# The depthwise convolution of a decoder layer laid out by four phases of the token index

**Profile.** The page is one execution under the profiler, slowest core; times in us unless marked ns, Lnnn a source line. Parts: engine busy times, 40 slices in busy tenths (PEclk is TensorE's granted clock), DMA queues, the critical chain, the costliest instruction groups (busy, mean ns, idle before and its releaser), DMA issues.

```text
span 1511.8 us, 30020 instructions; the slowest of 8 cores (1483.6 to 1511.8 us)
## 1 busy us (share of the span) xinstructions
PE 1271.5 (84%) x11060; PEld 699.4 (46%) x11060; DVE 882.0 (58%) x1640; ACT 474.4 (31%) x839; POOL 435.0 (29%) x622
## 2 busy tenths in 40 slices
PE   3667688767558888999789997898999999999994
PEld 2336544455335433545554544444445445444442
DVE  6664386627436778786114798866332343335776
ACT  3336333222223577246544001223104104203231
POOL 3449166554888820000000000000000361002333
PEclk9889999889879989999889999999999999999998
DMA  9745532268995311255882451002313104103122
GB/s 247 171 106 150 176 96 96 92 199 276 250 258 207 68 41 28 57 150 196 229 223 42 106 162 54 28 1 56 56 25 60 29 4 81 28 1 84 56 80 74
DMA packets 67196, 164.25 MB, mean 109 GB/s; under 512 B 15199, under 2 KB 40991, under 8 KB 58701
## 3 DMA queue, kind: packets, MB, share of 16 engines
q1 hardware_dynamic: 59565, 113.86, 24.5%
q0 software_dynamic: 4752, 34.83, 12.8%
q10 hardware_dynamic: 2736, 13.63, 2.6%
HBM read 159.86 MB, written 38.72 MB: 131 GB/s over the span
## 4 chain that ended last, share of the span: by engine, by line
PE 57%; DVE 17%; issue 8%; DMA 8%; ACT 6%; SPq 3%; DVEq 1%; POOL 0%; ACTq 0%; POOLq 0%
PE PS L1260 19%; PE PS L1278 16%; PE PS L1269 7%; PE PS L1467 4%; PE PS L1292 3%; DMA WSL<-winsc 2%; PE PS L1342 2%; DMA HJ<-hbsc 2%; DMA X<-sgsc 2%; PE PS L1317 1%; SPq L853 1%; ACT L1524 1%; DVE R L2274 1%; ACT CVN L1524 1%; DVE ST L2257 1%
## 5 line engine op out<-in xcount | busy, mean ns | idle before, releaser
L1278 PE MATMUL PS<-WSL,H 128*128 128x512 bf16 x1088 | 237.6, 381 | 9.4 <-DVE H L2232 9.4
L1065 POOL DMA_DIRECT2D WSL<-wall x25 | 14.0, 560 | 687.0 <-PE PS L1278 253.0
L1524 ACT ACTIVATE H<-PS,VECS 128x432 bf16<-128x432 f32 (+1 forms) x160 | 98.3, 622 | 307.5 <-PE PS L1260 307.5
L1269 PE MATMUL PS<-XB,WSL 128*128 128x440 bf16 (+1 forms) x800 | 165.5, 363 | 34.1 <-ACT G L1524 11.9
L1278 PEld LDWEIGHTS PS<-WSL,H 128*128 128x128 bf16 x1088 | 106.5, 98 | 139.5 <-issue 13.3
L2308 DVE TENSOR_TENSOR R<-PS,R 128x512 f32<-128x512 f32 x136 | 94.0, 691 | 118.4 <-PE PS L1278 118.4
L2232 DVE TENSOR_TENSOR H<-H 128x432 bf16<-128x432 bf16 (+1 forms) x160 | 73.1, 468 | 128.2 <-ACT H L1524 127.7
L1260 PE MATMUL PS<-X,WSL 128*128 128x432 bf16 (+1 forms) x640 | 126.3, 360 | 5.6 <-DVE X L2288 5.6
L1269 PEld LDWEIGHTS PS<-XB,WSL 128*128 128x128 bf16 x800 | 77.9, 99 | 112.3 <-issue 48.1
L1260 PE MATMUL PS<-X,WS 128*128 128x432 bf16 (+1 forms) x640 | 119.6, 347 | 0.0
L1269 PE MATMUL PS<-XB,W 128*128 128x440 bf16 (+1 forms) x480 | 100.0, 361 | 5.8 <-DVE GL L1994 5.7
(11 more groups left out here) (225 smaller groups left out, 2018.2 us busy)
## 6 DMA issues: line engine op xcount, KB each, us to landing
WSL<-wall POOLq DMA_DIRECT2D x25, 1024.0 KB, 9.5
WSL<-winsc ACTq DMA_DIRECT2D x11, 1024.0 KB, 8.3
X<-gsc SPq DMA_DIRECT2D x32, 303.0 KB, 6.4
XS<-xp SPq DMA_DIRECT2D x15, 512.0 KB, 10.9
R<-xp SPq DMA_DIRECT2D x15, 512.0 KB, 5.6
yp<-R SPq DMA_DIRECT2D x15, 512.0 KB, 2.6
X<-gsc SPq DMA_DIRECT2D x32, 220.0 KB, 7.1
WA<-winsc SPq DMA_DIRECT2D x5, 1024.0 KB, 5.7
```

The lines of the kernel that those rows point to most:

```text
L1269: ins = MM(shifts(b, t), lhsT=wm[:, kc, o4 * 128:(o4 + 1) * 128], rhs=x[:, kc], start=(kc == 0), stop=(kc == 7))
L1278: ins = MM(PS[:, b, :], lhsT=cols(act, 128 * r, 128)[:, kc, :], rhs=wm[:, kc, :], start=(kc == 0 and bias is None), stop=(kc == 7))
L1524: return ACT.activation(out=out, in_=in_, func=func, bias=bias, scale=scale)
```

**Old kernel.**

- time, median of 3 runs: 1510.45 us (1507.19 to 1511.19)
- the profiled execution's own time: 1512.86 us
- its span on the slowest core: 1511.8 us
- spans of the 8 cores: 1483.6 to 1511.8 us
- busy, share of the span: PE 84%, DVE 58%, ACT 31%, POOL 29%
- convolution stage, 362 to 487 us: first to last unit
- in it, column-tiled matmuls on the prompt's tokens: 59.5 + 14.3 us busy, 1024 + 256 of them
- in it, on the samples' tokens (128 columns): 13.7 us busy, 256 of them, among the others
- in it, TensorE waits for the load of state weights: 27.0 us in 5 waits
- in it, TensorE waits for the load of X4: 9.9 us in 2 waits
- DMA engines busy in 405 to 420 us: 1.00, 307 GB/s

**Computes.**

```python
def causal_depthwise_conv(hist, w, b):
    """hist: (N, K-1+L, C) with K-1 history rows; w: (K, C). Returns (N, L, C)."""
    out = lax.conv_general_dilated(hist, w[:, None, :], window_strides=(1,), padding='VALID',
                                   dimension_numbers=('NWC', 'WIO', 'NWC'), feature_group_count=1024)
    return out + b
# in trunk_layer, K = 31, 1024 channels:
glu = cg[..., :1024] * jax.nn.sigmoid(cg[..., 1024:])
hist = jnp.concatenate([conv_buf, glu], axis=1)       # prompt: zeros; sample: 30 rows of state
new_buf = hist[:, -30:]
cv = causal_depthwise_conv(hist, p['conv_w'], p['conv_b'])
cv = jax.nn.silu(layer_norm(cv, p['conv_ln_g'], p['conv_ln_b']))
pb = cv @ p['w_b_out'] + p['b_b_out']
```

**Change tried.** The gated inputs are written as four phases (token index modulo 4), and X4 holds each phase once: row block s of the 128 rows has phase s. A unit is now one phase's 512 outputs of a chunk, 9 (phases 0 and 1) or 8 (phases 2 and 3) groups of taps with a shifted column range each, and the fifth unit of a chunk computes the 128 sample outputs in four phases of 32. The meta tokens' convolution is left out, and their columns of CVN set to zero. The weight tables of the four phases differ in which row block holds which tap; they are moved from DRAM in blocks of partitions, 14 transfers per chunk. The samples' new inputs reach their buffer XSV in 16 small transfers. All of X4 is loaded in the stage ahead of the convolution.

```diff
+NPH = 516
+XPITCH = 520
+NTAP = 34
...
+TAP_ROW = [0, 9, 18, 26]
+TAP_MOVES = [(0, 0, 64, 64, 1, 0, 8), (0, 64, 128, 0, 0, 0, 8), (1, 0, 96, 32, 1, 0, 8), (1, 96, 128, 0, 0, 0, 8),
+             (2, 0, 128, 0, 0, 0, 8), (3, 0, 32, 96, 1, 0, 7), (3, 32, 128, 0, 0, 0, 8)]
+TAP_ZEROS = [(0, 0, 64), (8, 64, 128), (9, 0, 96), (17, 96, 128), (26, 0, 32)]
+XGROUPS = [(0,), (1,), (2, 3), (4, 5, 6, 7)]
...
-    gsc = K.dscr("gsc", [D, GPITCH], BF16)
-    sgsc = K.dscr("sgsc", [D, NSEQ * SROW], BF16)
+    gsc = K.dscr("gsc", [4, D, NPH], BF16)
...
-    X4 = K.sb("X4", [128, 2, 10852], BF16)
+    XSV = K.sb("XSV", [128, 32, 10 * NSEQ], BF16)
+    X4 = K.sb("X4", [128, 32, XPITCH], BF16)
+    TWB = K.sb("TWB", [128, 2, NTAP, 32], BF16)
...
+    def tap_slot(c):
+
+        if c < 6:
+            return WSL[:, c % 2, 0:3 * 32 * NTAP].rearrange("p (v m) -> p v m", m=96)
+        return view(X4, 8 * XPITCH * (c - 6), [(96, NTAP), (1, 96)])
+
+    def tap(c, v, jj):
+
+        return tap_slot(c)[:, v, 32 * jj:32 * jj + 32] if jj < 3 else TWB[:, c % 2, v, :]
...
-            if t == 0 and c == 0:
-                SP.wait_ge(*gz_out.last())
-            SP.dma_start(out=gsc[128 * c:128 * c + 128, GOFF + TOK0[t]:GOFF + TOK0[t] + npr],
-                         in_=GL[:, c, 0:npr]).then_inc(*gl_out[c].inc())
-            if t == LAST:
-                SP.dma_start(out=sgsc[128 * c:128 * c + 128, :],
-                             in_=GLUS[:, c, :, :].rearrange("p s r -> p (s r)")).then_inc(*gl_out[c].inc())
+            h0 = TOK0[t] // 4
+            SP.dma_start(out=gsc[:, 128 * c:128 * c + 128, h0:h0 + npr // 4].rearrange("s p h -> p s h"),
+                         in_=GL[:, c, 0:npr].rearrange("p (s h) -> p s h", s=4)).then_inc(*gl_out[c].inc())
...
-        def x4_load(c, part):
-
-            xv, xsv = x4(c)
-            if part == 0:
+        def x4_load(g):
+
+            for c in XGROUPS[g]:
                 SP.wait_ge(*AT["gl", LAST, c])
-            if c >= 2:
-                SP.wait_ge(*P_CV.at(0, 5 * (c - 2) + (1 if part == 0 else LAST)))
-            elif c == 0 and part == 0:
-                SP.wait_ge(*P_SI.at(1, 7))
-            o, n = (0, X4CUT) if part == 0 else (X4CUT, 2092 - X4CUT)
+                for s in range(4):
+                    SP.dma_start(out=X4[32 * s:32 * s + 32, 4 * c:4 * c + 4, 4:XPITCH],
+                                 in_=gsc[s, 128 * c:128 * c + 128, :].rearrange("(j c) t -> c j t", c=32)).then_inc(*x4_in[g].inc())
+            for c in XGROUPS[g]:
+                AT["x4", c] = x4_in[g].last()
+
+        def samples_move():
+
+            SP.wait_ge(*D_GLU.at(LAST, 7))
+            SP.wait_ge(*P_SI.at(1, 7))
             for s in range(4):
-                src = gsc[128 * c:128 * c + 128, s + o:s + o + n].rearrange("(j c) t -> c j t", c=32)
-                SP.dma_start(out=xv[s:128:4, :, o:o + n], in_=src).then_inc(*x4_in[part][c % 2].inc())
-                if part == 1:
-                    src = sgsc[128 * c:128 * c + 128, s:s + 621].rearrange("(j c) t -> c j t", c=32)
-                    SP.dma_start(out=xsv[s:128:4], in_=src).then_inc(*x4_in[part][c % 2].inc())
-            AT["x4", c, part] = x4_in[part][c % 2].last()
+                for jj in range(4):
+                    SP.dma_start(out=XSV[32 * s:32 * s + 32, jj:32:4, 8 * NSEQ:10 * NSEQ],
+                                 in_=GLS[32 * jj:32 * jj + 32, :, s, :]).then_inc(*gs_in.inc())
+            AT["gs"] = gs_in.last()
+
+        def taps_load(c, *free):
+
+            for f in free:
+                SP.wait_ge(*f)
+            place = ("s0", "s1")[c % 2]
+            base = 1024 * (c % 4)
+            full = cwsc[c // 4][:, base:base + 768].rearrange("p (g m) -> p g m", m=96)
+            rest = cwsc[c // 4][:, base + 768:base + 1024].rearrange("p (g m) -> p g m", m=32)
+            for s, p0, p1, q0, v0, g0, n in TAP_MOVES:
+                v = TAP_ROW[s] + v0
+                SP.dma_start(out=tap_slot(c)[p0:p1, v:v + n, :], in_=full[q0:q0 + p1 - p0, g0:g0 + n, :]).then_inc(*w_in[place].inc())
+                SP.dma_start(out=TWB[p0:p1, c % 2, v:v + n, :], in_=rest[q0:q0 + p1 - p0, g0:g0 + n, :]).then_inc(*w_in[place].inc())
+            AT["taps", c] = w_in[place].last()
...
+            if i == 0:
+                samples_move()
             if i == 2:
                 SP.wait_ge(*A_CST.at(0, 1))
                 ncs = ncv_s.rearrange("(s r) d -> s r d", r=HP)
                 for s_ in range(NSEQ):
                     SP.dma_start(out=ncs[s_, HP - TC:HP, :], in_=CSO[s_ * TC:(s_ + 1) * TC, 0, 0:D]).then_inc(*cv_out.inc())
-                SP.dma_start(out=ncv_p, in_=CSO[0:HP, 1, :]).then_inc(*cv_out.inc())
+                SP.dma_start(out=ncv_p, in_=CSO[2:HP + 2, 1, :]).then_inc(*cv_out.inc())
                 win_load(2, 0)
+                for g in range(4):
+                    x4_load(g)
             if i == 16:
-                load("s0", ("cw", 0), cwsc[0], P_U.at(0, 16 + 15), AT["cw", 0])
+                taps_load(0, P_U.at(0, 16 + 15), AT["cw", 0])
                 for t in (2, 3, 4):
                     us_store(t, 0)
-            if i in (6, 18):
-                x4_load(i // 18, 0)
-                x4_load(i // 18, 1)
-        load("s1", ("cw", 1), cwsc[1], P_U.at(0, 47), AT["cw", 1])
+        taps_load(1, P_U.at(0, 47))
...
-            if k % 5 in (1, LAST) and k < 30:
-                x4_load(k // 5 + 2, k % 5 // LAST)
+            if k % 5 == 4 and k < 30:
+                taps_load(k // 5 + 2, P_CV.at(0, k), AT["cw", 1])
...
-        for t in range(3):
-            scan_carry(t, 0)
-            scan_carry(t, 1)
+        scan_carry(1, 1)
+        scan_carry(2, 0)
+        scan_carry(2, 1)
         scan_carry(3, 0)
-        cast("s0", ("in", 8), P_CV.at(0, 19))
+        cast("s0", ("in", 8), P_CV.at(0, 24))
         scan_carry(3, 1)
         scan_carry(4, 0)
         cast("s2", ("bout", 1), P_SI.at(4, 7))
-        cast("s1", ("in", 9), P_CV.at(0, 39))
+        cast("s1", ("in", 9), P_CV.at(0, 29))
...
-        def conv(c, t):
-            nt = NT_OF[t]
-            ns, npr = new_tokens(t)
-            if t < 2:
-                PE.wait_ge(*AT["x4", c, t])
-            if t == 0:
-                if c % 4 == 0:
-                    PE.wait_ge(*AT["w", ("cw", c // 4)])
-            cw = PLACE["cw", c // 4].rearrange("p (n g m) -> p n g m", n=16, g=8)
-            xv, xsv = x4(c)
-            b = bank(("cv", 0, 5 * c + t))
-            for g in range(8):
-                for jj in range(4):
-                    op = slice(32 * jj, 32 * jj + 32)
-                    lhsT = cw[:, 4 * (c % 4) + jj, g, :]
-                    if t == LAST:
-                        rs = xsv[:, jj, :]
-                        rs = bass.AP(rs.tensor, rs.offset + 4 * g, [rs.ap[0], [SROW, NSEQ], [1, TC]])
-                        MM(PS[op, b, 0:ns].rearrange("p (s t) -> p s t", t=TC), lhsT=lhsT, rhs=rs,
-                           start=(g == 0), stop=False, skip_group_check=True, tile_position=(0, 32 * jj))
-                    ins = MM(PS[op, b, ns:nt], lhsT=lhsT, rhs=xv[:, jj, TOK0[t] + 4 * g:TOK0[t] + 4 * g + npr],
-                             start=(g == 0 and t < LAST), stop=(g == 7), skip_group_check=True,
-                             tile_position=(0, 32 * jj))
-            ins.then_inc(*P_CV.inc(0, 5 * c + t))
+        def conv(c, ph):
+
+            b = bank(("cv", 0, 5 * c + ph))
+            if ph == 0:
+                PE.wait_ge(*AT["x4", c])
+                PE.wait_ge(*AT["taps", c])
+                if c in (0, 1):
+                    PE.wait_ge(*D_SET.at(0, (S_T0, S_T1)[c]))
+                elif c >= 6:
+                    PE.wait_ge(*D_SET.at(0, (S_T6, S_T7)[c - 6]))
+            if c == 0 and ph == 4:
+                PE.wait_ge(*AT["hist"])
+                PE.wait_ge(*AT["gs"])
+            for s in (ph,) if ph < 4 else range(4):
+                a0 = 0 if s < 2 else 1
+                for a in range(a0, 9):
+                    for jj in range(4):
+                        op = slice(32 * jj, 32 * jj + 32)
+                        lhsT = tap(c, TAP_ROW[s] + a - a0, jj)
+                        if ph < 4:
+                            ins = MM(PS[op, b, :], lhsT=lhsT, rhs=X4[:, 4 * c + jj, a:a + 512], start=(a == a0), stop=(a == 8),
+                                     skip_group_check=True, tile_position=(0, 32 * jj))
+                        else:
+                            ins = MM(PS[op, b, 32 * s:32 * s + 32], lhsT=lhsT, rhs=XSV[:, 4 * c + jj, NSEQ * a:NSEQ * a + 2 * NSEQ],
+                                     start=(a == 0 and s == 0), stop=(a == 8), skip_group_check=True, tile_position=(0, 32 * jj))
+            ins.then_inc(*P_CV.inc(0, 5 * c + ph))
...
+            b = BANK["cv", 0, k]
+            if ph < 4:
+                act(CVN[:, c, NMETA + ph:TOK0[LAST]:4], PS[:, b, 0:436], AF.Identity, V("conv_b", c))
```

(116 more changed lines are left out.)

21 lines of the change are left out of this document (4 added, 17 removed).

**Estimate beforehand.** GpSimd's scans were taken to bound the convolution stage: 363 + 111 + 12 to 17 us put its end at 486 to 491 us, against 486 before. The forecast was 1509 us, range 1492 to 1524.

**After the run.** Run time went up by 2.4%.

The changed kernel took 1551.05 us (median; 1538.89 to 1570.66, 4 runs) against 1510.82 us (1507.19 to 1514.06), a ratio of 1.0245 with a 95% interval of 1.0201 to 1.0289, from which runs with one die at a lower clock are left out. It is slower by about 37 us. The forecast was 1509 us, range 1492 to 1524: the time lies outside it.

A forecast was written before the change was run, and what follows sets the result against it.

The forecast's parts named there:

- The waits that the change removes: Convolution stage: TensorE's 9.9 us waits for gated inputs should go, and part of its 27.0 us for state weights.
- TensorE's work: Convolution stage: 272 rounds of 512 columns take 62.5 us, 272 of 32 columns about 18 us, together 80 us.
- the way to a slow result: Convolution stage: 32-column rounds at 0.18 us make it TensorE's, 30 us more, about 1523 us; slower overall had 0.37.
- Earlier phases: Before the convolution: little gain by contiguous writes, and a cost for stores in 220-byte pieces; no size given.
- The scans as the limit: Convolution stage: GpSimd's back-to-back scans, 27.7 us each, 111 us in the sum, end last and set the stage's end.
- The later start of the scans: SyncE issues 16 sample moves ahead of its 16 small stores, so the scans start some 5 us after 357.77.
- TensorE's terms: Convolution stage: 80 us of rounds, 11 us state inputs, about 10 us remaining weight waits; TensorE alone some 15 us earlier.
- A stage's end at 486 to 491 us: Convolution stage: scans' start 363, plus 111 of scans, plus 12 to 17 to the end, against 486 before.

**Why the prediction was wrong.**

The main cause of the loss is DMA traffic that the change adds and that the forecast left out of its sum, in two places. First, each store of gated inputs now writes a channel's 880 bytes as four pieces of 220. With only this added to the kernel before, it took 1546.75 us, 1.9% (29 us) more. With only this taken back in the changed kernel, the ratio to before fell from 1.0245 to 1.0183, some 9 us; these two intervals overlap, but the first transpose of the gated inputs came at 291.5 us, where four kernels with the small pieces had it at 298.7 to 309.5. Second, TensorE waits for the convolution's weight tables, loaded for each chunk in four-fold copies. Without the loads for chunks 2 to 5, and with those of 6 and 7 early and without a quarter of their bytes, the stage fell from 137.4 to 122.3 us in the mean of the cores, against 125.4 before. With both taken away, and the sample moves placed later, the kernel took 1512.48 us, 0.998 of before. By stretches the loss is about 14 us up to the transposes (305.2 against 290.8), 9 us from there to the convolution, and 12 us in its stage. Each of the three taken back alone gave 9, 0 and 6 us; why they give so much more together isn't shown.

- **The waits that the change removes.** It was said that the 9.9 us for gated inputs would go and part of the 27.0 us for state weights. The first is gone and the second is 8.0 us. This step held, but TensorE's idle time in the stage did not fall (42.2 us before, 43.9 after, mean of the cores): other waits took the place.
- **TensorE's work.** It was put at 80 us, with 0.07 us for a round of four 32-column matmuls, and, as the way to a slow result, 0.18 us. The round takes 0.033 us, and all rounds together would take 68 us at the higher clock. But behind the longest wait for tables the granted clock was 0.50 (1.2 GHz), and in all some 50 of the 272 rounds of 512 columns took 0.42 us instead of 0.217. On the slowest core the convolution's matmuls were busy for 85 us. That 80 comes close is luck: a bound that was too high stood in for a clock that wasn't reckoned with. The slower way, by 0.18 us a round, wasn't the one that came true.
- **Earlier phases, the largest step that failed.** "The earlier phases gain little by contiguous writes, and pay for stores in 220-byte pieces" stood in the text without a price, and nothing for it was in the sum. It cost about 14 us in the changed kernel. No wait in the profile names these stores, though one lands after 6.5 us instead of 2.2. The cost comes by what shares the engines. Their share by that queue rose from 41.1% to 53.9% in the first 296 us, the state weights landed after 9.2 us instead of 5.7, and TensorE waited for loads there for 8.0 us instead of 2.8 (13.5 us in the kernel before with the small stores, 2.0 us in the changed one without them; means of the cores). These waits are less than the delay; how the rest of it comes about wasn't traced.
- **The weight tables, missing from the sum.** The prediction counted traffic saved and never traffic added. This term was taken as nothing. The tables were 2 MB in two loads, and are now about 8 MB, each chunk's 1 MB having to come between the end of chunk c and the start of chunk c + 2. TensorE waits 27.1 us for them on the slowest core, and 17 us more in places that the trace calls "issue"; that a part of this is of the same kind is likely but not shown. It isn't the number of issues: with 4 transfers for a chunk instead of 14 the stage was 137.6 us, unchanged. What fell when most of the loads were left out was above all idle time, from 43.9 to 31.5 us in the mean of the cores. How far bytes, pieces, and the place in SyncE's queue behind the H0S loads share the 15 us wasn't tried apart.
- **The scans as the limit.** It was said that GpSimd's scans run back to back for 111 us and set the end of the stage. They did before. In the changed kernel they didn't: a weight transfer in GpSimd's order waits for convolution unit 24 instead of 19, and stood there for 14.6 us on the slowest core. In the mean of the cores the two scans around it ended 36.7 us apart instead of 29.2, and 31.0 us with the tables' loads left out. A chain taken as fixed had a wait in it on the very stage that the change touches.
- **The later start of the scans, by some 5 us.** The first scan of tile 2 ended 13.7 us later in the mean of the cores (389.0 against 375.4), of which 7.9 are the first stretch. The remaining 5.8 agree with the estimate, and so does its reason: with the 16 sample moves behind the weight load that scan ended 11 us earlier after the transposes (79.3 instead of 90.3). But the convolution then started only 2.6 us earlier, as TensorE waited 11.5 us for its first weight tables. SyncE issues these behind the 16 moves and the 32 loads of X4, which together hold it for 34 to 37 us, in either order. The forecast had no term for that. No run took the loads of X4 away from there.
- **The sum itself.** TensorE's terms, 80, 11 and 10 us, make 101 of 125 us, which is 24 us less and not the 15 that were given. A stage's end at 486 to 491 us against 486 gives a time of 1510 to 1516 us, above the 1509 that was forecast. Neither slip is what put the forecast wrong.

The Trainium skill, "DMA: Bandwidth & Descriptors", section Specifications, asks for at least 512 B in a transfer for full rate, and says that below this the engine reads, modifies and writes. The trace agrees as to the effect: in 220-byte pieces the same 110 KB landed after 6.5 us instead of 2.2. No run here tells a cost of the short write from a cost of each packet. The same page's Rules for kernel authors advise to merge many small transfers into a large one; with 4 transfers in place of 14 and the same bytes nothing was gained here, in a run whose packets stayed nearly as many (87889 instead of 89169).

**What to carry to other kernels.**

Count the packets a change adds, not only the bytes it saves: here bytes fell by 8%, packets rose by 33%, and the kernel became 2.4% slower. A transfer nobody waits for still has a price, paid by the loads that share the engines, and it is best measured by adding it alone to the kernel before. A wait in front of matmuls costs more than itself: the rounds behind it took 0.42 us instead of 0.22 here. When a chain of another engine is taken as a stage's limit, look in that engine's program for waits on the stage itself, and price every load that a new layout must repeat.

**What the runs showed of the hardware.**

- An added packet took about 49 ns of a DMA engine in the first 296 us. In the convolution stage the SyncE queue's packets took 55 ns before (21840 packets, 21.85 MB, 59.6% of 125 us on 16 engines) and 52 ns after (20505 packets, 11.84 MB, 46.6% of 143 us): about half the bytes in each, nearly the same time.
- Rounds of four 128-row by 32-column matmuls of 32 columns follow each other every 0.033 us, 8 ns for one, with their weight loads between them.
- After TensorE had stood for 11.6 us its granted clock was 0.50 (421 to 424 us), and rounds of four 512-column matmuls followed each other every 0.42 us, where they otherwise took 0.22.
- A single DMA issue on SyncE, mostly 0.4 to 0.6 us, took 7.6 us in a stretch in which the DMA engines were busy for 94% (H0S<-h0im at 388.20).
